# One VectorE product of 640 columns per expert row in place of two of 320

## What was changed

The two products `w * wt` of 320 columns become one of 640. It waits for both Gelu halves, and the counts on `w_mul` go from two to one per row. The consuming of gathers around it changes from 4 tenths, first product, up to 6 tenths, second product, to 5 tenths, the one product. What follows (up to 7 or 10 tenths, then the split) stays.

```diff
             def load_wt(n):
                 if n >= 2:
-                    sp.wait_ge(w_mul, 2 * (n - 1))
+                    sp.wait_ge(w_mul, n - 1)
...
-                act.wait_ge(w_mul, 2 * n + 2)
+                act.wait_ge(w_mul, n + 1)
...
-            def multiply(n, c):
-                cols = slice(c * HT, (c + 1) * HT)
+            def multiply(n):
                 dve.wait_ge(wt_in[n % 2], 16 * (n // 2 + 1))
-                dve.wait_ge(gelu_done, 2 * n + c + 1)
-                dve.tensor_tensor(w[:, n % 2, cols], w[:, n % 2, cols], wt[:, n % 2, cols], ALU.mult
-                                  ).then_inc(w_mul, 1)
+                dve.wait_ge(gelu_done, 2 * n + 2)
+                dve.tensor_tensor(w[:, n % 2, :], w[:, n % 2, :], wt[:, n % 2, :], ALU.mult).then_inc(w_mul, 1)
...
-                part(4)
-                multiply(n, 0)
-                part(6)
-                multiply(n, 1)
+                part(5)
+                multiply(n)
                 part(7 if taken else 10)
                 split_w(n)
```

## What the kernel has to compute

```python
s = jnp.einsum("phcd,cnd->phcn", q, sub_keys)
sv, si = lax.top_k(s, PEER_TOPK)
...
eidx = jnp.take_along_axis(cidx, ti, axis=-1)       # 8 heads x 16 experts per token
g = jax.nn.softmax(tv, axis=-1)
u = jnp.take(expert_u, eidx, axis=0)
act = jax.nn.gelu(jnp.einsum("phkd,pd->phk", u, xt), approximate=False)
vv = jnp.take(expert_v, eidx, axis=0)
return jnp.einsum("phk,phkd->pd", g * act, vv)
```

## Where the time went without the edit

| what | value |
|---|---|
| median time | 3419.92 us |
| the profiled execution: its time, its span | 3411.1 us, 3409.3 us |
| VectorE (DVE) busy | 2918.9 us, 86% |
| TensorE (PE) busy | 3076.2 us, 90% |
| GpSimd (POOL) busy | 1906.9 us, 56% |
| ScalarE (ACT) busy | 1048.6 us, 31% |
| gathers' DMA queue (q0) | 551.26 MB, 42.2% of the 16 DMA engines' span |
| mean granted TensorE clock | 0.955 of full speed |

### Profiler output for the unedited kernel

How to read it: one execution, slowest core, us unless ns; L and a number is a source line. 1 busy time by engine, 2 the same in 40 slices (tenths; PEclk the granted TensorE clock), 3 DMA queues, 4 the chain that set the end, 5 groups by cost and what they waited for, 6 DMA issues and landing times.

```text
span 3409.3 us, 48921 instructions
## 1 busy us (share of the span) xinstructions
PE 3076.2 (90%) x17637; PEld 2698.0 (79%) x17637; DVE 2918.9 (86%) x6485; ACT 1048.6 (31%) x2143; POOL 1906.9 (56%) x1740
## 2 busy tenths in 40 slices
PE   7999999978779989569999999999999999999995
PEld 4488888746779989458888888888888888888884
DVE  5555567648399999989999999999999999999997
ACT  2122222231067777622222122222222122222222
POOL 0000000000079999777776777777677767777775
PEclk8999999989899999779999999999999999999997
DMA  6322231173323454499999999999999999999995
GB/s 214 127 50 50 51 91 51 48 261 131 132 63 70 93 112 90 100 379 390 389 385 372 375 386 393 388 373 375 385 380 390 381 373 373 390 396 390 370 367 193
DMA packets 430334, 880.17 MB, mean 258 GB/s; under 512 B 196183, under 2 KB 218071, under 8 KB 428683
## 3 DMA queue, kind: packets, MB, share of 16 engines
q0 software_dynamic: 151968, 551.26, 42.2%
q1 hardware_dynamic: 276794, 324.20, 29.3%
q10 hardware_dynamic: 1328, 1.57, 0.1%
HBM read 809.65 MB, written 67.27 MB: 257 GB/s over the span
## 4 chain that ended last, share of the span: by engine, by line
DVE 22%; PE 12%; issue 10%; DMA 6%; POOL 6%; ACT 1%; DVEq 0%; POOLq 0%; ACTq 0%; SPq 0%
DVE arena L1950 10%; POOL arena L1768 6%; PE a L1815 5%; PE v L1837 4%; DVE arena L1941 4%; DMA arena<-in_expert_u,experts 3%; DVE vlo L1964 3%; PE vr L1837 3%; DVE ulo L1956 1%; DVE arena L1987 1%; DMA arena<-in_expert_v,experts 1%; DMA arena<-in_expert_v 1%; DVE w L1971 1%; DVE wlo L1976 1%; DMA h2T<-h_d 1%
## 5 line engine op out<-in xcount | busy, mean ns | idle before, releaser
L1768 POOL DMA_INDIRECT arena<-in_expert_u,experts x512 | 702.0, 1371 | 246.8 <-issue 128.4
L1768 POOL DMA_INDIRECT arena<-in_expert_v,experts x512 | 684.2, 1336 | 265.4 <-DVE arena L1950 138.6
L1950 DVE SCALAR_TENSOR_TENSOR arena<-arena,wgt 128x1024 f32<-128x1024 f32 x508 | 651.0, 1282 | 27.7 <-DMA arena<-in_expert_v,experts 3.8
L1941 DVE CUSTOM_DVE_ANT_1 arena<-arena,h2T 128x1024 f32<-128x1024 f32 x512 | 608.9, 1217 | 29.8 <-DMA arena<-in_expert_u,experts 20.7
L1480 POOL TENSOR_SCALAR hotJ<-cst,pickT 128x128 f32<-128x128 f32 x640 | 442.5, 708 | 129.1 <-ACT pickT L1453 96.5
L1815 PE MATMUL a<-h2T_hi,uhi 128*128 128x320 f32 x2048 | 346.7, 312 | 47.2 <-DVE ulo L1956 47.2
L1837 PE MATMUL v<-vhi,whi 128*128 128x512 f32 x768 | 306.6, 399 | 84.5 <-DVE vlo L1964 70.6
L1815 PEld LDWEIGHTS a<-h2T_hi,uhi 128*128 128x128 f32 x2048 | 316.4, 190 | 54.1 <-DVE ulo L1956 49.2
L1815 PE MATMUL a<-h2T_lo,uhi 128*128 128x320 f32 x2048 | 344.7, 311 | 0.0
L1815 PE MATMUL a<-h2T_hi,ulo 128*128 128x320 f32 x2048 | 342.6, 309 | 0.0
L1815 PEld LDWEIGHTS a<-h2T_lo,uhi 128*128 128x128 f32 x2048 | 313.8, 189 | 0.0
(11 more groups left out here) (321 smaller groups left out, 5999.2 us busy)
## 6 DMA issues: line engine op xcount, KB each, us to landing
arena<-in_expert_v SPq DMA_DIRECT2D x128, 512.0 KB, 8.3
ub<-in_expert_uT SPq DMA_DIRECT2D x126, 512.0 KB, 7.2
weight_d<-arena SPq DMA_DIRECT2D x10, 4096.0 KB, 21.0
arena<-weight_d SPq DMA_DIRECT2D x128, 320.0 KB, 6.4
wa<-in_w_ada SPq DMA_DIRECT2D x8, 2048.0 KB
W<-in_w_heads SPq DMA_DIRECT2D x8, 2048.0 KB, 13.6
wa_o<-in_w_ada SPq DMA_DIRECT2D x4, 2048.0 KB
wq<-in_w_pq SPq DMA_DIRECT2D x4, 2048.0 KB, 16.6
```

Source lines behind the costliest of these rows:

```text
L1768: pool.indirect_dma_start(ring[:, r, :], None, table, bass.IndirectOffsetOnAxis(experts[:, gb, k % SLOTS:k % SLOTS + 1], 0)).then_inc(land ...
L1941: dve.tensor_tensor_reduce(u, u, h2, 1.0, 0.0, ALU.mult, ALU.add, dots[:, k:k + 1]).then_inc(used, 1)
L1950: dve.scalar_tensor_tensor(dst, src, wk, dst, ALU.mult, ALU.add).then_inc(used, 1)
```

## Forecast, written ahead of the run

The prediction took VectorE's in-order list as the expert stage's tightest bound, with TensorE and DMA close. A likely 7.7 us saving, taken as 7 to 8 us with gather losses and shorter ScalarE waits cancelling, gave 3412 us, range 3403 to 3420 us.

## Measured

Slower: a run takes 0.71% more time than it did.

The changed kernel takes 3441.78 us (median of 6 runs, 3434.93 to 3449.43); the kernel before, timed beside it, 3419.57 us (6 runs, 3407.67 to 3423.72). The ratio is 1.0071, with a 95% interval of 1.0050 to 1.0091: the change makes the kernel 22 us slower. Of these 38 us 9 lie ahead of the first use of a gathered row (1465.1 and 1474.2 us into the traces), where the two kernels are the same, and 30 between the first use and the last.

What follows compares the result with a forecast made beforehand.

Steps and rivals of the forecast that it cites:

- The saving: VectorE's list in the expert stage: one 640-column product for two of 320 saves 0.06 us per row, 7.7 us over 128 rows.
- the new place of the product costs nothing: Expert stage: ScalarE's rounding and VectorE's remainder get the product no later; needing both Gelu halves at once adds no visible cost.
- the loss to the gathers: Expert stage: with a DMA share near one, a faster VectorE may only wait longer for gathered rows; no separate size given.
- shorter waits: ScalarE's waits in the expert stage get shorter, cancelling what waiting for gathers loses; no separate size given.
- its way to a slower kernel: Gathers in the expert stage: 0.2 us more waiting per row against 0.06 saved, about 3438 us; slower by over 0.2%: chance 0.09.
- bunched uses that empty the ring: Expert stage: changed bunching of gathers empties their ring at more places, 0.2 us more waiting per row.

## Review

### Why the prediction was wrong

**The saving was right.** The prediction worked from starts and not from durations, and took 0.06 us per row off VectorE's list. From start to start a product of 320 columns held VectorE 0.403 us and the one of 640 columns 0.737 us (medians of the two traces), so 2 x 0.403 - 0.737 = 0.07 us, or 9 us over 128 rows.

**The step that failed** is the prediction's claim that the new place of the product costs nothing, and with it the claim that the loss to the gathers would cancel against shorter waits. Two products of 320 columns, each alone between uses of gathered rows, had been two breaks in VectorE's list; one product is one break. That was worth more than 9 us, in two ways. Mainly, GpSimd's issue of a gather came to take 1.44 us on average in place of 1.35 us, and VectorE stood idle 24.6 us more before its dot products; besides, sums that follow each other directly cost 11.5 us. The prediction did name more waiting for gathers, 0.2 us per row, as its way to a slower kernel of about 3438 us, and that size was about right (24.6 us are 0.19 us per row); but it took the cause to be bunched uses that empty the ring, not slower issues, and had no term for the sums, so that its 3438 us lies near the measured time is in part luck.

**First and mainly: GpSimd issues gathers more slowly.** A rerun with two products of 320 columns back to back at the new place took 3444.88 us, as slow as the change (3441.78 us), so the separation matters and not the width. Why is seen where GpSimd's issues stand beside VectorE's operations. Timeline of the kernel before (start, duration, operation):

```profile
2409.69 1.22 DVE L1941 CUSTOM_DVE_ANT_1 arena<-arena,h2T 128x1024 f32<-128x1024 f32 x1
...
2410.84 0.49 DVE L1971 TENSOR_TENSOR w<-w,arena 128x320 f32<-128x320 f32 x1
2410.88 1.25 POOL L1768 DMA_INDIRECT arena<-in_expert_u,experts  x1 [0.30 <-issue]
...
2411.24 1.22 DVE L1941 CUSTOM_DVE_ANT_1 arena<-arena,h2T 128x1024 f32<-128x1024 f32 x1
...
2412.38 1.22 DVE L1941 CUSTOM_DVE_ANT_1 arena<-arena,h2T 128x1024 f32<-128x1024 f32 x1
2412.44 1.98 POOL L1768 DMA_INDIRECT arena<-in_expert_u,experts  x1 [0.30 <-issue]
...
2413.53 1.22 DVE L1941 CUSTOM_DVE_ANT_1 arena<-arena,h2T 128x1024 f32<-128x1024 f32 x1
...
2414.67 0.48 DVE L1971 TENSOR_TENSOR w<-w,arena 128x320 f32<-128x320 f32 x1
2414.72 1.25 POOL L1768 DMA_INDIRECT arena<-in_expert_u,experts  x1 [0.30 <-issue]
```

The same stretch of a group of the kernel after:

```profile
2433.82 1.22 DVE L1941 CUSTOM_DVE_ANT_1 arena<-arena,h2T 128x1024 f32<-128x1024 f32 x1
2433.88 1.97 POOL L1768 DMA_INDIRECT arena<-in_expert_u,experts  x1 [0.31 <-issue]
...
2434.96 1.22 DVE L1941 CUSTOM_DVE_ANT_1 arena<-arena,h2T 128x1024 f32<-128x1024 f32 x1
...
2436.11 1.22 DVE L1941 CUSTOM_DVE_ANT_1 arena<-arena,h2T 128x1024 f32<-128x1024 f32 x1
2436.15 1.99 POOL L1768 DMA_INDIRECT arena<-in_expert_u,experts  x1 [0.30 <-issue]
...
2437.26 1.22 DVE L1941 CUSTOM_DVE_ANT_1 arena<-arena,h2T 128x1024 f32<-128x1024 f32 x1
...
2438.40 0.82 DVE L1970 TENSOR_TENSOR w<-w,arena 128x640 f32<-128x640 f32 x1
2438.45 1.58 POOL L1768 DMA_INDIRECT arena<-in_expert_u,experts  x1 [0.30 <-issue]
...
2439.14 1.22 DVE L1941 CUSTOM_DVE_ANT_1 arena<-arena,h2T 128x1024 f32<-128x1024 f32 x1
...
2440.34 1.97 POOL L1768 DMA_INDIRECT arena<-in_expert_u,experts  x1 [0.30 <-issue]
...
2442.17 0.68 DVE L1985 TENSOR_TENSOR arena<-v,arena 128x512 f32<-128x512 f32 x1
2442.61 0.94 POOL L1768 DMA_INDIRECT arena<-in_expert_u,experts  x1 [0.30 <-issue]
```

An issue that begins just after VectorE has begun a long operation ends 0.89 us after VectorE's next start (2411.24 + 0.89 = 2410.88 + 1.25; 2434.96 + 0.89 = 2433.88 + 1.97). The median is 0.89 us too, over the 572 issues of the kernel before that took more than 1 us and had no idle time of VectorE behind its operation. GpSimd's next issue follows 0.30 us later, 1.19 us after VectorE's start. VectorE's dot products follow each other in 1.14 us, so it comes 0.05 us too late and waits for one more start: a gather every 2.28 us while VectorE uses one every 1.14 us. A product of 320 columns gives the next start after 0.40 us, and the issue takes 1.25 us; a product of 640 columns gives it after 0.74 us, and the issue takes 1.58 us. An issue held by a sum that the next sum waits for ends 0.71 us after the next sum's start, but as long after the first sum's start (2.09 us) as with another operation behind it: by these times it is the end of VectorE's operation that lets the issue go on. Over the stage 132 issues took 1.2 to 1.3 us before and 8 after, those of up to 0.95 us went from 284 to 184, and those of 1.9 us or more from 207 to 240.

What VectorE runs, and how far it has come with it, decides: of the issues that began while it added a result in PSUM to a sum (one input in SBUF), all 93 of the kernel before and all 84 of the one after took 0.93 to 0.95 us; of those that began in a dot product or a sum of gathered rows (two inputs in SBUF), about 1 in 10 did. Of those that began in a product of 320 columns (two inputs in SBUF as well) 110 of 164 did, 105 of them in its last 0.06 us. The Trainium skill says on the page SBUF — State Buffer, in Who interferes with whom, that a VectorE instruction with two inputs in SBUF contends with a GpSimd instruction that reads SBUF, since its second input comes through the shared read interface. The trace agrees, as far as durations can show it, for the issue of an indirect DMA whose list of rows lies in SBUF; whether it is the reading of that list that is held up, they do not show.

GpSimd's issues for the dot products (1450 to 3300 us, before and after) waited 80.7 us for VectorE to free a buffer before and 33.2 us after, so it was less often the buffers, and more often the issues themselves, that held them back:

```profile
L1768 POOL DMA_INDIRECT arena<-in_expert_u,experts x508 | 698.2, 1374 | 230.3 <-issue 127.4 <-DVE dots L1941 80.7 <-DVE arena L1950 22.1
L1768 POOL DMA_INDIRECT arena<-in_expert_u,experts x512 | 762.4, 1489 | 210.3 <-issue 146.6 <-DVE dots L1941 33.2 <-POOLq L1250 15.6
```

The 378 GB/s that the DMA engines of the changed kernel moved from 2000 to 2200 us were not their limit: with the product left out they moved 392 GB/s in the same stretch (last value).

```profile
2000.00:2200.00 200.00, 196.69 (x1080) 176.23 (x1078) 185.28 (x268) 47.05 (x67) 155.82 (x115) 1.00 1.01 392
```

That the slower issues cost the time was tested with useless work. With 256 memsets of 32 columns added to the changed kernel, one behind every fourth use of a gathered row, it took 3430.49 us, where the changed kernel took 3441.78 us (the ratios to the kernel before, 1.0050 and 1.0071, have intervals that overlap); with the same 256 memsets in pairs right behind the products it took 3451.16 us (1.0103, clear of the spread ones' interval). The stretches of dot products took 923.7 us in the first trace and 942.2 us in the second (940.8 us in the changed kernel, 918.4 us before). The dot products' wait for gathers was 17.1 us in the first and 43.9 us in the second (44.1 us in the changed kernel, 20.7 us before). A timeline of the first shows one of the openings:

```profile
2415.58 1.97 POOL L1769 DMA_INDIRECT arena<-in_expert_u,experts  x1 [0.30 <-issue]
...
2417.84 0.09 DVE L1945 MEMSET blank<- 128x32 f32 x1
2417.84 1.26 DVE L1942 CUSTOM_DVE_ANT_1 arena<-arena,h2T 128x1024 f32<-128x1024 f32 x1
2417.85 0.94 POOL L1769 DMA_INDIRECT arena<-in_expert_u,experts  x1 [0.30 <-issue]
```

The issue at 2417.85 would have been the next one to miss; beside the memset it takes 0.94 us.

**Second: sums that follow each other directly.** In the other half of each block of gathers every sum needs the sum before it. In the kernel before a product stood between two of them; timeline:

```profile
2397.47 1.28 DVE L1950 SCALAR_TENSOR_TENSOR arena<-arena,wgt 128x1024 f32<-128x1024 f32 x1
2398.66 0.48 DVE L1971 TENSOR_TENSOR w<-w,arena 128x320 f32<-128x320 f32 x1
2399.07 1.28 DVE L1950 SCALAR_TENSOR_TENSOR arena<-arena,wgt 128x1024 f32<-128x1024 f32 x1
```

In the kernel after two run as a pair (x2 is two operations in one row):

```profile
2400.03 2.66 DVE L1950 SCALAR_TENSOR_TENSOR arena<-arena,wgt 128x1024 f32<-128x1024 f32 x2
...
2402.61 0.82 DVE L1974 TENSOR_TENSOR wlo<-w,whi 128x640 fp32r<-128x640 f32 x1
```

A sum followed by another operation holds VectorE 1.20 us; followed by a sum it holds it 1.38 us, since the second waits for the first to end. Direct pairs went from 224 to 288, and 64 x 0.18 = 11.5 us.

**The sum.** Between the profiled executions the stretches of dot products grew by 22.4 us (918.4 to 940.8 us) and those of sums by 7.8 us (958.4 to 966.1 us). In the first the idle time before a use of a gather grew by 24.6 us (29.8 to 54.4 us) and the product saved 4.4 us; in the second pairs cost 11.5 us and the product saved 4.4 us. That is 20.2 + 7.1 = 27.3 of the 30.2 us. The medians of all runs differ by 22 us; these sums are of one traced execution each.

**What stays open.** Stepping the two lists through with these durations gave for every test whether the time would rise or fall against the changed kernel, but not by how much: with the product left out, 94 us less for VectorE, the kernel took 3391.65 us, where a bound on VectorE's list alone gave 3345 to 3370 us and the step model 3400 to 3425 us. Memsets of 128 columns gave no more than those of 32 (3433.12 us). How wide a break has to be, and how much of the 22 us a better spread would bring back, was not settled.

### What to carry to other kernels

Where, as here, one engine's issue of DMAs has to find its openings between another engine's operations, the order of that engine's list can set the rate of the DMAs: a small operation alone between long ones can be worth more than the time it takes, and to merge or bunch such operations is not free even if every wait in the profile behind them is near zero. Before moving an operation, look at the durations of the issuing engine's DMAs beside the other engine's starts; if they come in steps (0.94, 1.25, 1.58, 1.97 us here) the two are locked together. And look for dependent operations that the moved one had kept apart.

### What the runs showed that was not expected

- The issue of one and the same 512 KB gather took 0.93 to 2.0 us (but for two of the 1024), in steps that follow from where it began in VectorE's operation.
- Work added to VectorE, which is busy some 95% of this stage, did not lengthen the kernel and seems to have shortened it: with 256 memsets spread among the gathers it took 3430.49 us in place of 3441.78 us, and its stretches of dot products 923.7 us in place of 940.8 us, though the intervals of the two ratios overlap.
- A memset of 32 columns has a duration of 85 ns in the profile, but two behind each other held VectorE only 0.04 us each from start to start.
